# Attention score bias added by VectorE in place in PSUM, and a buffer of its own for W_o's squares, in a hybrid decoder layer

## The edit

The bias products go. TensorE writes only q times k, and one VectorE instruction for each head adds a bias and takes the minimum over the row, in place in PSUM: out = (scores + bias) x scale, with scale = -(2 ** -(h + 1)) and the negated sink as the minimum's start. One 128x256 matrix of distances serves all heads, since q is scaled beforehand by 0.125 x 2 ** (h + 1). The exponential gets scale -1. The squares of W_o's output go to a bf16 buffer, so the wait for the DMAs on z moves from ScalarE's squares to VectorE's z. The sample copies that read z are issued earlier, and the bias load is 128x256 values where it was 128x2048. A few small tiles move into a space that is free by then.

```diff
-            t.B = sb(s1, "B", [128, 2, 2, 2, 256], BF16)
+            t.B = sb(s1, "B", [128, 256], BF16)
...
+            t.sq_out = sb(s1, "sq_out", [128, 512], BF16)
...
         if p == 0:
-            pe.wait_ge(s.d_bias, 16)
             pe.wait_ge(s.q0_zero, 3)
         if B == 0:
             pe.wait_ge(s.q0z, 2)
-        k0 = 240 if B == 0 else 0
         for g in range(2):
             wait_bank(claim(QKB[g], s.probs, 8 * p + 4 * half + 2 * g + 2))
-        for m in range(2):
-            for g in range(2):
-                gs, ms = slice(64 * g, 64 * g + 64), slice(64 * m, 64 * m + 64)
-                pe.matmul(out=bank(t, QKB[g])[ms, :].rearrange("p (i k) -> p i k", i=2)[:, :, k0:256], lhsT=t.ident_b[gs, gs],
-                          rhs=t.B[gs, half, m, :, k0:256], start=True, stop=False)
         for i in range(2):
             for g in range(2):
                 gs = slice(64 * g, 64 * g + 64)
                 ch = 2 * half + i
                 if B == 0:
                     ins = pe.matmul(out=bank(t, QKB[g])[:, i * 256 + 240:i * 256 + 256], lhsT=t.q0T[gs, ch, :], rhs=t.k0m[gs, :],
-                                    start=False, stop=(i == 1))
+                                    start=True, stop=True)
                 else:
                     ins = pe.matmul(out=bank(t, QKB[g])[:, i * 256:(i + 1) * 256], lhsT=t.qT[sn % 2][gs, ch, bi * 128:(bi + 1) * 128],
-                                    rhs=t.kT[sn % 2][gs, bi * 128:bi * 128 + 256], start=False, stop=(i == 1))
+                                    rhs=t.kT[sn % 2][gs, bi * 128:bi * 128 + 256], start=True, stop=True)
         ins.then_inc(s.qk, 1)
...
-            out, bias, scale = t.qT[sn % 2][:, i, :], t.fmq[:, i:i + 1], 0.125
+            out, bias, scale = t.qT[sn % 2][:, i, :], t.fmq[:, i:i + 1], t.qsc[:, i:i + 1]
...
                 act.activation(out=t.P[half][:, n, k0:256], in_=bank(t, QKB[j])[:, i * 256 + k0:(i + 1) * 256], func=AF.Exp,
-                               bias=t.nm[p % 2][:, h:h + 1], scale=1.0, accum_out=t.den[p % 2][:, h:h + 1]).then_inc(s.probs, 1)
+                               bias=t.nm[p % 2][:, h:h + 1], scale=-1.0, accum_out=t.den[p % 2][:, h:h + 1]).then_inc(s.probs, 1)
...
     def g_sq(p, half):
-        if p == 1 and half == 0:
-            act.wait_ge(s.d_hb, 128)
-            act.wait_ge(s.d_new, 48)
-        if p >= 2 and half == 0:
-            act.wait_ge(s.d_z[p % 2], z_dmas(p - 2))
+        if p > 0 or half > 0:
+            act.wait_ge(s.g_sq, 2 * p + half)
         act.wait_ge(s.wo_mm, 2 * p + half + 1)
-        act.activation(out=t.z[p % 2][:, half * 512:(half + 1) * 512], in_=bank(t, st.ring[("wo", p, half)]), func=AF.Square,
+        act.activation(out=t.sq_out[:], in_=bank(t, st.ring[("wo", p, half)]), func=AF.Square,
                        accum_out=t.ssq[4 + p % 2][:, half:half + 1]).then_inc(s.g_sq, 1)
...
         B = ORD[p]
         k0 = 240 if B == 0 else 112 if B == 1 else 0
-        h = heads(half, j)[0]
+        n = 4 * p + 2 * half + j
         dve.wait_ge(s.qk, 2 * p + half + 1)
+        if n == 0:
+            dve.wait_ge(s.d_bias, 16)
+        if p >= 2 and half == 0 and j == 0:
+            dve.wait_ge(s.probs, 8 * (p - 1))
         if p >= 2 and half == 0 and j == 0:
             dve.wait_ge(s.sd, p - 1)
-            dve.wait_ge(s.probs, 8 * (p - 1))
-        step(dve.tensor_reduce(out=t.mx[p % 2][:, h:h + 2], in_=bank(t, QKB[j]).rearrange("p (i k) -> p i k", i=2)[:, :, k0:256],
-                               axis=AX.X, op=ALU.max))
-        dve.tensor_scalar(out=t.nm[p % 2][:, h:h + 1], in0=t.mx[p % 2][:, h:h + 1], scalar1=-1.0, scalar2=t.nsink[:, h:h + 1],
-                          op0=ALU.mult, op1=ALU.min)
-        dve.tensor_scalar(out=t.nm[p % 2][:, h + 1:h + 2], in0=t.mx[p % 2][:, h + 1:h + 2], scalar1=-1.0, scalar2=t.nsink[:, h + 1:h + 2],
-                          op0=ALU.mult, op1=ALU.min).then_inc(s.scores, 1)
+        for i in range(2):
+            h = heads(half, j)[i]
+            ins = dve.tensor_tensor_reduce(out=bank(t, QKB[j])[:, i * 256 + k0:(i + 1) * 256], in0=bank(t, QKB[j])[:, i * 256 + k0:(i + 1) * 256], in1=t.B[:, k0:256],
+                                           scale=-(2.0 ** -(h + 1)), scalar=t.nsink[:, h:h + 1], op0=ALU.add, op1=ALU.min,
+                                           accum_out=t.nm[p % 2][:, h:h + 1])
+        ins.then_inc(s.scores, 1)
...
         dve.wait_ge(s.g_rstd, p + 1)
         if p == 0:
             dve.wait_ge(s.d_gpm, 16)
+        if p == 1:
+            dve.wait_ge(s.d_hb, 128)
+            dve.wait_ge(s.d_new, 48)
+        if p >= 2:
+            dve.wait_ge(s.d_z[p % 2], z_dmas(p - 2))
         for half in range(2):
             dve.scalar_tensor_tensor(out=t.z[p % 2][:, half * 512:(half + 1) * 512], in0=bank(t, st.ring[("wo", p, half)]),
                                      scalar=t.stat[4 + p % 2][:, 1:2], in1=t.g_post_mix_bc[:, half * 512:(half + 1) * 512],
...
+    for i in range(4):
+        for g in range(2):
+            dve.memset(t.qsc[64 * g:64 * g + 64, i:i + 1], 2.0 ** (4 * g + i - 2)).then_inc(s.qsc, 1)
+    dve.wait_ge(s.qsc, 8)
...
     load_x(11)
+    sp.wait_ge(s.z0, 2)
+    for h in range(8):
+        sp.dma_start(out=t.vn_hb[h * 16:(h + 1) * 16, :], in_=t.z0[0:NS, 128 + (h // 4) * 64:128 + (h // 4 + 1) * 64]).then_inc(s.d_hb, 16)
+    sp.dma_start(out=d.k_sample[:, 127, :], in_=t.z0[0:NS, 0:128]).then_inc(s.d_new, 16)
+    sp.dma_start(out=d.v_sample[:, 127, :], in_=t.z0[0:NS, 128:256]).then_inc(s.d_new, 16)
+    sp.dma_start(out=d.pool_sample[:, 14, :], in_=t.z0[0:NS, 256:768]).then_inc(s.d_new, 16)
     load_x(12)
...
-    bias = np.empty((128, 8, 256), np.float32)
-    for h in range(8):
-        bias[:, h] = np.where(valid, -slopes[h] * dist.astype(np.float32), NEG)
-    bias = bias.reshape(2, 64, 2, 2, 2, 256).transpose(2, 1, 3, 0, 4, 5).reshape(128, 8 * 256)
+    bias = np.where(valid, -dist.astype(np.float32), np.float32(NEG * 256)).astype(np.float32)
```

## The program it belongs to

```python
s = jnp.einsum('...qkgd,...skd->...kgqs', q, k) * SM_SCALE          # 8 heads of 64, 2 kv heads
s = s - slopes[:, :, None, None] * dist                              # slope of head h: 2 ** -(h + 1)
s = jnp.where(valid, s, -jnp.inf)                                    # 0 <= dist <= 128
m = jnp.maximum(jnp.max(s, axis=-1, keepdims=True), sink)
p = jnp.exp(s - m)
w = p / (jnp.sum(p, axis=-1, keepdims=True) + jnp.exp(sink - m))
attn = jnp.einsum('...kgqs,...skd->...qkgd', w, v)
...
mix = jnp.concatenate([rms_norm(attn, g_attn_out), rms_norm(pool, g_pool_out)], axis=-1) @ w_o
x = x + rms_norm(mix, g_post_mix)
x = x + rms_norm(conv_ffn(rms_norm(x, g_pre_ffn) @ w_up), g_post_ffn)
```

## The kernel as it stood

| what | value |
|---|---|
| measured time, median of 3 | 1475.55 us (1473.4 to 1479.08) |
| span of the profiled execution, slowest core | 1477.7 us |
| TensorE busy | 1380.5 us (93%) |
| VectorE busy | 975.8 us (66%) |
| ScalarE busy | 798.4 us (54%) |
| 360 to 420 us (mixer): TensorE, VectorE, ScalarE busy | 55.12, 48.70, 45.66 of 60 us |
| 97 to 104 us: TensorE, VectorE, ScalarE busy | 2.05, 3.42, 0.88 of 7 us |
| bias products | 264, the first at 42.7 us, the last at 505.0 us |
| from one score reduction to the next of the pair | 270.16 to 271.20 us |

### Its profile

How to read it: one execution, slowest core, us unless ns; L and a number is a source line. 1 busy time by engine, 2 the same in 40 slices (tenths; PEclk the granted TensorE clock), 3 DMA queues, 4 the chain that set the end, 5 groups by cost and what they waited for, 6 DMA issues and landing times.

```text
span 1477.7 us, 28531 instructions; the slowest of 8 cores (1463.6 to 1477.7 us)
## 1 busy us (share of the span) xinstructions
PE 1380.5 (93%) x8818; PEld 701.6 (47%) x8818; DVE 975.8 (66%) x1927; ACT 798.4 (54%) x1784; POOL 523.8 (35%) x628
## 2 busy tenths in 40 slices
PE   4779897989989889899999999999999999999997
PEld 2445554545555434454454454454454454444454
DVE  3667666778788847448648738738827837846871
ACT  3668575878877635235435526526616625634631
POOL 2533524436536343223314313314413323322321
PEclk9899999999999989999999999999999999999999
DMA  8845345486767579610220130030040031032004
GB/s 251 261 113 130 87 99 125 94 177 144 166 129 126 119 138 199 162 35 15 50 51 15 30 72 15 29 72 15 16 86 15 16 77 24 1 62 37 12 6 68
DMA packets 51091, 123.37 MB, mean 83 GB/s; under 512 B 13969, under 2 KB 23279, under 8 KB 50880
## 3 DMA queue, kind: packets, MB, share of 16 engines
q0 software_dynamic: 21040, 51.75, 22.4%
q1 hardware_dynamic: 29336, 69.66, 15.3%
q10 hardware_dynamic: 568, 0.14, 0.0%
HBM read 104.92 MB, written 37.33 MB: 96 GB/s over the span
## 4 chain that ended last, share of the span: by engine, by line
PE 80%; DVE 6%; issue 5%; DMA 3%; ACT 2%; POOL 1%; SPq 1%; ACTq 0%; DVEq 0%; POOLq 0%
PE ps L504 40%; PE ps L1951 20%; PE ps L623 6%; PE ps L730 5%; PE ps L677 2%; DVE mx L1210 1%; PE ps L820 1%; PE ps L719 1%; PE ps L1930 1%; PE ps L695 1%; DMA W_up<-w_in 1%; DMA z<-xp 1%; ACT P L965 1%; PE ps L659 1%; PE ps L669 1%
## 5 line engine op out<-in xcount | busy, mean ns | idle before, releaser
L2113 DVE SCALAR_TENSOR_TENSOR act_out<-ps,cwb,act_out 128x510 f32<-128x510 f32 x672 | 461.5, 743 | 164.2 <-ACT act_out L515 162.0
L515 ACT ACTIVATE act_out<-ps,cwb 128x510 f32<-128x510 f32 x352 | 274.5, 780 | 308.4 <-PE ps L504 294.6
L550 POOL TENSOR_TENSOR act_out<-act_out 128x510 bf16<-128x510 f32 x176 | 226.7, 1291 | 421.3 <-ACT act_out L522 421.3
L504 PE MATMUL ps<-xT,W_up 128*128 128x512 bf16 x1536 | 340.3, 384 | 5.1 <-DVE act_out L533 3.4
L1951 PE MATMUL ps<-W_dn,act_out 128*128 128x512 bf16 (+1 forms) x1408 | 310.7, 380 | 0.0
L504 PEld LDWEIGHTS ps<-xT,W_up 128*128 128x128 bf16 x1536 | 151.1, 99 | 189.4 <-issue 15.3
L1951 PEld LDWEIGHTS ps<-W_dn,act_out 128*128 128x128 bf16 (+1 forms) x1408 | 150.1, 108 | 147.6 <-issue 3.9
L504 PE MATMUL ps<-xT,W_in 128*128 128x512 bf16 x640 | 141.2, 382 | 0.0
L504 PE MATMUL ps<-xT,up_pool 128*128 128x512 bf16 x640 | 140.6, 381 | 0.0
L1561 POOL TENSOR_TENSOR stat<-stat,mhalf 128x1 f32<-128x1 f32 (+1 forms) x103 | 64.4, 626 | 203.7 <-DVE stat L413 203.3
L2037 ACT ACTIVATE z<-ps 128x512 f32<-128x512 f32 (+2 forms) x66 | 39.3, 595 | 171.4 <-PE ps L1951 171.4
(11 more groups left out here) (220 smaller groups left out, 1568.0 us busy)
## 6 DMA issues: line engine op xcount, KB each, us to landing
act_out<-xp SPq DMA_DIRECT2D x32, 512.0 KB, 5.6
z<-xp POOLq DMA_DIRECT2D x32, 512.0 KB, 6.2
y_prompt<-z SPq DMA_DIRECT2D x32, 512.0 KB, 3.0
x_in<-y_prompt SPq DMA_DIRECT2D x28, 512.0 KB, 4.3
y_prompt<-z POOLq DMA_DIRECT2D x24, 512.0 KB, 5.5
W_up<-w_up POOLq DMA_DIRECT2D x16, 384.0 KB, 5.8
W_dn<-w_down POOLq DMA_DIRECT2D x2, 2816.0 KB, 39.4
W_up<-w_in SPq DMA_DIRECT2D x8, 640.0 KB, 12.0
```

The lines of the kernel that those rows point to most:

```text
L504: ins = pe.matmul(out=bank(t, bk), lhsT=up_weights(t, hv, j, c), rhs=t.x1nT[:, c, :], start=(c == 0), stop=(c == 7))
L515: act.activation(out=cc_of(t, k, hv)[:, 0:WOUT], in_=bank(t, up_bank(k, hv))[:, 2:512], func=AF.Identity, bias=t.cwb[:, ch, 3:4], scale=t. ...
L550: pool.tensor_tensor(out=t.a_sb[:, j, 0:WOUT], in0=cc_of(t, k, 0)[:, 0:WOUT], in1=cc_of(t, k, 1)[:, 0:WOUT], op=ALU.mult).then_inc(s.a_mul, 1)
L2113: dve.scalar_tensor_tensor(out=c, in0=bank(t, up_bank(k, hv))[:, i:i + WOUT], scalar=t.cwb[:, hv * NJ + j, i:i + 1], in1=c, op0=ALU.mult, ...
```

## Measured

Run time went down by 1.1%.

| | before | after |
|---|---|---|
| median of all runs, us | 1478.75 | 1454.2 |
| ratio after/before | | 0.9891, 95% interval 0.986 to 0.9923 |
| span of the profiled execution, us | 1477.7 | 1452.8 |
| last attention step of the mixer, median of 8 cores, us from the start | 513.6 | 495.9 |
| median core's span, us | 1470.4 | 1451.2 |

The ratio is that of undisturbed runs, and makes 16.1 us of 1475.55; one of the four after the change took 1474.22 us, with two cores at a lower clock (0.966 and 0.965), and the other three 1453.95 to 1454.2 us, so the usual gain is nearer to 20 us. In the traces 17.7 of the 19.2 us of the median core were gained before the last attention step, so nearly all of it in the mixer.

What follows compares the result with a forecast made beforehand. TensorE, nearly always busy, was taken to set the mixer's pace. Bias products 9 us, waits on z 5 and 1 us, and bias load 1 us made 16 us together, VectorE about even: 1460 us, range 1449 to 1472 us.

Steps and rivals of the forecast that it cites:

- The bias products, half of them hidden: Mixer, TensorE: 27 us of products at most; the half before the pool products buys nothing; 9 us counted.
- The other half: First heads' bias products in each mixer slot: removing them is worth up to 13 us, 9 us counted after some loss.
- VectorE about even: Mixer score path: a pair of heads takes 1.0 us fused against 1.04 us before, so VectorE's cost stays about even.
- The waits on z: Mixer, ScalarE's squares no longer wait for DMAs reading z: 5 us for the first hole, 1 us for the others.
- The hole at 97 to 104 us: Mixer stretch with TensorE busy 2.05 of 7 us, where ScalarE waits on z; its removal was counted as 5 us.
- A shorter bias load at the start: Kernel start: a bias load of an eighth of the size saves 1 us.
- The slower side: Mixer, VectorE: fused operations of about 0.7 us add 1.3 us a slot, delay exponentials, near 1485 us; slower 0.10.

## Review

### Why the time was right and its parts were not

The forecast was 1460 us (1449 to 1472) from 1475.55 us, 16 us gained; measured was a ratio of 0.9891, 16.1 us. **The main cause of the gain is VectorE's shorter score path**, which the forecast had counted as even. A pair of heads took 1.04 us by a reduction and two small operations and takes 0.80 us by two fused ones. Giving VectorE this time back in the changed kernel, by two throwaway 128x1 operations for each pair, moved the last attention step of the mixer from 495.9 to 503.5 us (medians of 8 cores): 7.6 of the 17.7 us that the traces show gained there. The bias products account for 3.8 us and the squares' buffer for 6.4 us, if the buffer is counted first.

That the total came out right was luck: one term was too large by 5 us and one of 7 to 8 us was missing. The close agreement is chance also in the measurement. Three of the four runs behind the ratio took 1454 us, and the changed kernel with only the sample copies issued late again, which reaches its last attention step at the same time, had a ratio of 0.9866, 19.8 us.

- *The bias products, half of them hidden: 9 us.* The mechanism was right. With the bias products' set between the products with v (PV) and the pool products gone, TensorE waited 0.76 instead of 0.42 us for the attention scaling, as said. The other half was sized too large: each set was taken at its 0.41 us of busy time, but moved the start of q times k by 0.34 us only, and the transposes of the mixer input then waited for ScalarE (3.5 us over the mixer, 0.3 before), so a regular slot gained 0.20 us, 13.12 to 12.92. Slots that take 12.05 us now gained nothing from it: with products of the same size put back they still took 12.05 us. Over the mixer these products moved the last attention step by 3.8 us (to 499.7).
- *VectorE about even: 0 us.* This step failed. The fused operation was estimated at 0.5 us with its row result; it starts every 0.40 us, the read of the accumulator running beside the next one. And the difference was taken to be worth nothing, since TensorE was said to set the pace of the whole mixer. In the slots that take 12.05 us now, VectorE is busy for 11.31 of 12.04 us on the profiled core, and the four score operations of a half stand in the chain that ended last. There the 0.25 us a pair cost 0.3 us a slot when put back. That explains about 1 us. Most of the 7.6 us, 4.9 us, came in three slots near the start of the mixer (the fourth, fifth and ninth: 2.1, 0.9 and 1.9 us), partly through TensorE's clock. Where the clock stayed full, the fourth slot went from 13.35 to 14.2 us; where it fell, to 15.4 us.
- *The waits on z: 5 + 1 us.* The hole at 97 to 104 us went, TensorE busy for 5.28 of the 7 us where it was 2.05. With only the buffer for the squares added to the kernel before, the time fell to 0.9969 of it, 4.6 us, and by 6.4 us in the mixer's traces. So the sum was about right for this half by itself. It can't be added to the others as it stands: the bias change without the buffer moved the last attention step by 16.5 of the 17.7 us, as only three of the 8 cores still had the early hole then, and most had lost the later ones. That the sample copies are issued earlier had no part: with them issued late again the step came at 495.8 us, against 495.9.
- *A shorter bias load at the start: 1 us.* It brought nothing: the first attention scaling starts at 67.1 us and started at 66.8.
- *The slower side: a fused operation of 0.7 us.* It didn't come. (Two of these for each of four pairs would make 1.4 us a slot more, not the 1.3 us given.) That VectorE's time could fill up the slots and hold the exponentials back was the right mechanism all the same, and worked in the other direction.

A part of the gain went through TensorE's clock. Before, it was granted 0.50 of the full clock, the 1.2 GHz level, from 104 to 110 us, behind the hole; the same stretch now has 1.00. Between the first and the last attention step a core spent 26.0 us at this level before and 14.2 us after, in the mean of the 8. With the small throwaway operations on VectorE it was 23.4 us again, with the throwaway products 15.3 us. Half of such time is lost at most, so an estimate for the clock's part is up to 5.9 of the 17.7 us, and up to 4.6 of VectorE's 7.6 us. How the rest divides over the waits was not separated. What sets off each fall is not shown either: behind an eighth slot of 15.8 us on all cores, the ninth of the changed kernel had 0.89 on two cores and 1.00 on six.

### What to carry to other kernels

In a stage where the busiest engine is over 90% busy on average, look for the slots in which another engine is nearly full, here VectorE with 11.3 of 12.0 us. Taking 0.25 us a pair, 33 us in all, off VectorE was worth twice what taking 27 us of products off TensorE was, though TensorE was the busier one. Take from the rows when the next operation starts, not how long one is busy, for the price of a removed or an added one. And put both halves of a change back one at a time, with throwaway work of the same size and form: a right total says nothing of its terms. Put them back together too, as two halves that remove the same holes can't be added. Last, read the granted clock beside each slot's length: a slot that is 1 to 2 us longer may owe most of it to the clock.

### What the runs showed of the hardware

- A VectorE sum of 128x88 with both inputs in SBUF took 245 ns in the median and up to 1118 ns when GpSimd sums in SBUF ran beside it (33 of 132 took over 300 ns, each beside a GpSimd operation), while 128x1 operations with one tensor input, in the same places, never took over 222 ns. The Trainium skill, page "SBUF — State Buffer", section "SBUF: two separate sides", says that VectorE and GpSimd share one pair of ports as an exclusive lock, which a VectorE operation with two SBUF inputs needs; the trace agrees, with 1.07 us beside three GpSimd sums.
- The fused operation in place in PSUM, 256 columns with one input in PSUM and one in SBUF, starts every 0.40 us with its row result. The Trainium skill, page "VectorE: DVE Perf Modes", section "Two Vector instructions with no wait between them", says that an operation which also writes out its accumulator is two instructions; the trace agrees, and shows the second (0.14 us) beside the next operation.
- The same slot of the same kernel took 13.6 us on six cores with TensorE's full clock and 15.3 us on two with a granted clock of 0.89 (the ninth slot of the changed kernel).
- Two halves of the change met the same holes: the 18th and the 26th slot, of 13.35 and 14.91 us before, fell to about 12.3 us with the buffer alone and to 12.05 us with the bias change alone.
